# Scale and shift of the feed-forward inputs: ScalarE's operation made by GpSimd

**Trace summary.** How to read it: one execution, slowest core, us unless ns; L and a number is a source line. 1 busy time by engine, 2 the same in 40 slices (tenths; PEclk the granted TensorE clock), 3 DMA queues, 4 the chain that set the end, 5 groups by cost and what they waited for, 6 DMA issues and landing times.

```text
span 1589.4 us, 23338 instructions; the slowest of 8 cores (1559.1 to 1589.4 us)
## 1 busy us (share of the span) xinstructions
PE 1351.8 (85%) x8104; PEld 727.8 (46%) x8104; DVE 783.6 (49%) x1248; ACT 540.1 (34%) x940; POOL 39.9 (3%) x73
## 2 busy tenths in 40 slices
PE   1588899446779999999999987788999999999884
PEld 0233465223335555555554444445555555554441
DVE  0244455237675543444444455667544444444476
ACT  1465247436754311111111166776311111111242
POOL 0000000000000000000000000000000000000000
PEclk9867789768889999999999998889999999999997
DMA  8920767656001362643404100000830303000033
GB/s 151 222 49 3 131 106 135 115 99 106 1 1 18 64 107 54 99 94 60 81 1 80 25 1 1 1 1 1 159 80 1 60 1 60 1 1 1 1 84 129
DMA packets 53472, 94.83 MB, mean 60 GB/s; under 512 B 11632, under 2 KB 45552, under 8 KB 46448
## 3 DMA queue, kind: packets, MB, share of 16 engines
q0 software_dynamic: 17104, 67.69, 24.9%
q1 hardware_dynamic: 36256, 25.64, 6.2%
HBM read 144.11 MB, written 8.39 MB: 96 GB/s over the span
## 4 chain that ended last, share of the span: by engine, by line
PE 66%; DVE 10%; DMA 9%; issue 8%; ACT 6%; SPq 1%; DVEq 0%; ACTq 0%; POOL 0%; POOLq 0%
PE ps L720 18%; PE ps L731 18%; PE ps L746 15%; DMA sb<-adaw 4%; DVE sb L1073 4%; PE ps L680 3%; PE ps L677 3%; DMA sb<-x 2%; PE ps L692 2%; PE ps L661 2%; DVE sb L1021 2%; PE ps L706 2%; ACT sb L882 1%; DMA sb<-w 1%; ACT sb L838 1%
## 5 line engine op out<-in xcount | busy, mean ns | idle before, releaser
L746 PE MATMUL ps<-sb 128*128 128x416 bf16 (+2 forms) x1760 | 354.7, 339 | 38.3 <-DVE sb L1073 38.1
L1073 DVE SCALAR_TENSOR_TENSOR sb<-ps,sb 128x416 f32<-128x416 f32 (+2 forms) x560 | 351.7, 640 | 50.2 <-PE ps L746 17.9
L720 PE MATMUL ps<-sb 128*128 128x416 bf16 (+2 forms) x1760 | 362.5, 348 | 0.0
L731 PE MATMUL ps<-sb 128*128 128x416 bf16 (+2 forms) x1760 | 350.7, 340 | 0.0
L912 ACT ACTIVATE sb<-ps 128x416 f32<-128x416 f32 (+2 forms) x220 | 112.5, 511 | 680.7 <-PE ps L720 680.3
L1067 DVE TENSOR_TENSOR sb<-ps,sb 128x416 bf16<-128x416 f32 (+2 forms) x220 | 128.7, 585 | 428.3 <-PE ps L731 422.3
L746 PEld LDWEIGHTS ps<-sb 128*128 128x128 bf16 x1760 | 166.5, 97 | 186.1 <-issue 63.3
L720 PEld LDWEIGHTS ps<-sb 128*128 128x128 bf16 x1760 | 171.5, 98 | 147.2 <-issue 14.7
L731 PEld LDWEIGHTS ps<-sb 128*128 128x128 bf16 x1760 | 168.4, 96 | 143.8 <-issue 1.7
L838 ACT ACTIVATE sb<-sb 128x416 bf16<-128x416 f32 (+5 forms) x240 | 119.9, 535 | 71.9 <-DVE sb L1073 49.9
L882 ACT ACTIVATE sb<-sb 128x416 bf16<-128x416 f32 (+3 forms) x160 | 113.1, 730 | 74.2 <-DVE sb L1021 74.1
(11 more groups left out here) (60 smaller groups left out, 696.2 us busy)
## 6 DMA issues: line engine op xcount, KB each, us to landing
sb<-adaw POOLq DMA_DIRECT2D x24, 1024.0 KB, 10.2
sb<-wg POOLq DMA_DIRECT2D x8, 1024.0 KB, 10.1
sb<-wu POOLq DMA_DIRECT2D x8, 1024.0 KB, 16.3
sb<-wd POOLq DMA_DIRECT2D x8, 1024.0 KB, 21.8
sb<-x SPq DMA_DIRECT2D x4, 1664.0 KB, 13.1
y<-sb SPq DMA_DIRECT2D x4, 1664.0 KB, 6.6
sb<-w POOLq DMA_DIRECT2D x6, 1024.0 KB, 11.5
sb<-sb SPq DMA_DIRECT2D x64, 65.5 KB, 3.5
```

The lines of the kernel that those rows point to most:

```text
L720: m = e.matmul(cols(pair_banks(s)[0], n), ring[slot_of(L, p)][0][:, kc, fi * 128:(fi + 1) * 128], uv(k, j, kc), start=kc == 0, stop=kc == ...
L731: m = e.matmul(cols(pair_banks(s)[1], n), ring[slot_of(L, p)][1][:, kc, fi * 128:(fi + 1) * 128], uv(k, j, kc), start=kc == 0, stop=kc == ...
L746: m = e.matmul(out_bank(s)[:, :n], ring[slot_of(L, p)][2][:, fi, do * 128:(do + 1) * 128], z[:, fi, :n], start=fi == 0, stop=fi == nf - 1)
L1073: e.scalar_tensor_tensor(xv(k, j, c), cols(out_bank(s), n), gate, xv(k, j, c), ALU.mult, ALU.add).then_inc(dve_x.sem, 1)
```

**Starting point.**

| | before |
|---|---|
| median of 3 runs, us | 1578.12 |
| profiled execution: its own time, us | 1590.95 |
| profiled execution: span of its slowest core, us | 1589.4 |
| granted TensorE clock of that core | 0.926 |
| PE busy, us | 1351.8 |
| DVE busy, us | 783.6 |
| ACT busy, us | 540.1 |
| GpSimd (POOL) busy, us | 39.9 |

**Reference program.**

```python
def rms_norm(x, g):
    y = xf * lax.rsqrt(jnp.mean(xf * xf, axis=-1, keepdims=True) + EPS)
    return (y * g.astype(jnp.float32)).astype(x.dtype)

def modulate(h, shift, scale):
    return h * (1.0 + scale[:, None, :]) + shift[:, None, :]

def swiglu_ffn(h, w_gate, w_up, w_down):
    return (jax.nn.silu(h @ w_gate) * (h @ w_up)) @ w_down

def reference(x, c, ...):
    c_act = jax.nn.silu(c)
    for i in range(DEPTH):
        mod = c_act @ ada_w[i] + ada_b[i]
        sh_m, sc_m, g_m, sh_f, sc_f, g_f = jnp.split(mod, N_ADA, axis=-1)
        h = modulate(rms_norm(x, norm_mix_g[i]), sh_m, sc_m)
        y = conformer_conv(h, ...) if i % 2 == 0 else multiscale_pool(h, ...)
        x = x + (1.0 + g_m)[:, None, :] * y
        h = modulate(rms_norm(x, norm_ffn_g[i]), sh_f, sc_f)
        y = swiglu_ffn(h, w_gate[i], w_up[i], w_down[i])
        x = x + (1.0 + g_f)[:, None, :] * y
    return rms_norm(x, final_g)
```

**Modification.** For `f0` and `f1` (5 tiles x 8 chunks each, 80 steps) the scale and shift is issued on GpSimd as a `tensor_scalar` with multiply and add, with the same input, the same output, and two per-partition scalars. It signals a new semaphore `pool_h`; the gate matmuls and DVE's reuse of `TB` wait on that instead of ACT's `act_tb`. ACT keeps `a1`, `pm` and the LayerNorm.

```diff
--- before.py
+++ after.py
@@ -361,6 +361,7 @@
         ZERO_I = {s: i for i, s in enumerate(ZERO)}
         TBS = of("sc", "ln")
         TBS_I = {s: i for i, s in enumerate(TBS)}
+        FFN_H = [s for s in of("sc") if s[1] in ("f0", "f1")]
         STS = of("st")
         UNITS = []
         for s in of("g"):
@@ -395,7 +396,8 @@
         act_sq = Ev(sem("act_sq"), of("sq"))
         act_mean = Ev(sem("act_mean"), TILES)
         act_rt = Ev(sem("act_rt"), of("rt"))
-        act_tb = Ev(sem("act_tb"), TBS)
+        act_tb = Ev(sem("act_tb"), [s for s in TBS if s not in FFN_H])
+        pool_h = Ev(sem("pool_h"), FFN_H)
         act_sg = Ev(sem("act_sg"), PAIR)
         act_v = Ev(sem("act_v"), of("conv"))
         act_xb = Ev(sem("act_xb"), of("xb"))
@@ -558,6 +560,16 @@
                     e.dma_start(out=d[:, :nf, :],
                                 in_=wd_d[L, :, f0 * D:(f0 + nf) * D].rearrange("p (f c) -> p f c", f=nf)).then_inc(d_rg[2][s], 16)
 
+                def modulated(s):
+                    _, k, j, c = s
+                    n = ncols(k, j)
+                    L = 1 if k == "f1" else 0
+                    e.wait_ge(dve_tb.sem, dve_tb.at[s])
+                    if j == 0 and c == 0:
+                        e.wait_ge(dve_der.sem, dve_der.at[(1, "gf") if L else (0, "ffn")])
+                    e.tensor_scalar(uv(k, j, c), cols(TB[TBS_I[s] % 2], n), DER[:, L, 3, c:c + 1], mod_vec(L, 3)[:, c:c + 1],
+                                    ALU.mult, ALU.add).then_inc(pool_h.sem, 1)
+
                 ada(0)
                 ada(1)
                 e.wait_ge(d_x[0], 16)
@@ -578,6 +590,8 @@
                         w2(s[1])
                     elif s[0] == "wt":
                         weights(s[1], s[2])
+                    elif s in FFN_H:
+                        modulated(s)
                     elif s[0] == "pool":
                         e.wait_ge(pe_out.sem, pe_out.at["dn", 0, NP - 2, NTL - 1, NCH - 1])
                         e.dma_start(out=PW, in_=pw_d.rearrange("p (g k c) -> p g k c", g=4, k=2)).then_inc(d_pw, 16)
@@ -716,7 +730,7 @@
                         e.wait_ge(d_rg[0][slot_of(L, p)], ring_need(L, p))
                     for kc in range(NCH):
                         if p == 0 and fi == 0:
-                            e.wait_ge(act_tb.sem, act_tb.at["sc", k, j, kc])
+                            e.wait_ge(pool_h.sem, pool_h.at["sc", k, j, kc])
                         m = e.matmul(cols(pair_banks(s)[0], n), ring[slot_of(L, p)][0][:, kc, fi * 128:(fi + 1) * 128],
                                      uv(k, j, kc), start=kc == 0, stop=kc == NCH - 1)
                     m.then_inc(pe_g.sem, 1)
@@ -860,14 +874,13 @@
                 def normed(s):
                     _, k, j, c = s
                     n = ncols(k, j)
-                    L = 1 if k in ("pm", "f1") else 0
-                    mix = k in ("a1", "pm")
-                    gm = DER[:, L, 0 if mix else 3, :]
-                    sh = mod_vec(L, 0 if mix else 3)
+                    L = 1 if k == "pm" else 0
+                    gm = DER[:, L, 0, :]
+                    sh = mod_vec(L, 0)
                     e.wait_ge(dve_tb.sem, dve_tb.at[s])
                     a = PH * TB0[j]
                     src = cols(TB[TBS_I[s] % 2], n)
-                    dst = cols(HA[:, c, a:a + n], n) if k == "a1" else uv(k, j, c)
+                    dst = cols(HA[:, c, a:a + n], n)
                     if k == "pm":
                         if c == 0 and j:
                             e.wait_ge(pe_q.sem, pe_q.at["q", j - 1, 3, 1])
@@ -941,11 +954,9 @@
                         square(s)
                     elif s[0] == "rt":
                         root(s)
-                    elif s[0] == "sc":
+                    elif s[0] == "sc" and s[1] in ("a1", "pm"):
                         if s == ("sc", "a1", 0, 0):
                             e.wait_ge(dve_der.sem, dve_der.at[0, "mix"])
-                        if s == ("sc", "f0", 0, 0):
-                            e.wait_ge(dve_der.sem, dve_der.at[0, "ffn"])
                         if s == ("sc", "pm", 0, 0):
                             e.wait_ge(dve_der.sem, dve_der.at[1, "gf"])
                         normed(s)
@@ -1009,7 +1020,11 @@
                 def tb_free(s):
                     i = TBS_I[s]
                     if i >= 2:
-                        e.wait_ge(act_tb.sem, act_tb.at[TBS[i - 2]])
+                        t = TBS[i - 2]
+                        if t in FFN_H:
+                            e.wait_ge(pool_h.sem, pool_h.at[t])
+                        else:
+                            e.wait_ge(act_tb.sem, act_tb.at[t])
                     return TB[i % 2]
 
                 def scaled(s):
```

**Forecast.** Neither stretch was taken as bound by one engine; idle time was a relay between PE, DVE and ACT. From 1578 us, minus 7 for ACT's freed order, plus 4 for buffer returns, came 1575 us, range 1560 to 1595.

**Effect.** New time over old: 1.0053, so slower.

The changed kernel takes 1585.97 us, the median of 7 runs (lowest 1583.10), beside 1577.68 us for the kernel before in as many runs of its own (1575.15 to 1579.12). The ratio is 1.0053, with a 95% interval of 1.0035 to 1.0071: it is slower by 0.35 to 0.71%. Medians here are over all runs of a kernel, while ratios leave out disturbed ones; on the two chips that ran the experiments the kernel before had a median of 1586 us, so only ratios are compared across chips.

What follows compares the result with a forecast made beforehand.

Steps and rivals of the forecast that it cites:

- 58.6 us taken from ACT, little of it on the path: Both feed-forward stretches: 80 ACT operations of 733 ns removed; in the second, L882 has about 7 us of the chain.
- A fifth of ACT's waits for DVE, 7 us, would reach PE: Both stretches: ACT waited 19.3 + 16.8 us for DVE's multiplication; freeing its order wins an estimated 7 us on PE.
- An operation of GpSimd of 0.7 to 1.3 us: Both stretches: assumed length of each of 80 added GpSimd operations, which no profile row showed.
- A twentieth of a microsecond lost on PE for each of 80 chunks, 4 us in all: Both stretches: DVE, in order, can wait for the two buffers GpSimd returns, updates behind it; gives back 4 us.
- GpSimd's weight loads would wait for PE far longer than the chunks hold them: GpSimd's order: its weight loads already wait far longer for PE than the new chunks would hold them; no size given.
- The rival: DVE's two-SBUF-input operations and GpSimd exclude each other: 0.4 us per 80 chunks, 32 us, half on PE, 1594 us; no separate chance.

**Why the direction was wrong.**

The forecast was 1575 us, slightly faster, and 1586 us came; the range reached to 1595.

**The main cause.** DVE's multiplication reads two operands from SBUF, and GpSimd's scale and shift, which reads SBUF too, is held up while it runs. An operation that takes 0.69 us undisturbed takes 1.11 us beside it. There are only two buffers between the two engines, so in the second feed-forward, where a tile's eight chunks come in one burst, DVE gets on by one chunk every 1.03 us where it was 0.87 us. It stands there with the residual updates behind it in its order, and PE waits for those. The second half of the change (the second feed-forward's chunks) costs 6.35 us that way. Three runs carry this: with GpSimd doing only the second feed-forward's chunks the loss is all there (1.0034 of the time before); with four buffers in place of two it is gone (0.9987); and with two buffers, and GpSimd filling with constants for 0.89 us a chunk without reading, it is gone too (0.9972, and 7.7 us less than with the change in the stretch of the pooling mixer).

The Trainium skill, page "SBUF — State Buffer", section "Who interferes with whom", states that a VectorE instruction with two SBUF inputs contends with a GpSimd instruction that reads SBUF, and not with one that only writes it. The trace agrees: 1107 against 684.5 ns for the reading operation, 445 ns with and without for the fill.

**Where the time went.** The stretch from the load of the pooling mixer's weights to the load behind the first piece of the second feed-forward holds all of the second half. "GpSimd fills only" means that it writes constants, once or twice a chunk, and reads nothing. For each kernel the table gives medians over the eight cores of one profiled execution, in us. "Bursts" is the time from the first to the eighth multiplication of DVE, summed over the five tiles; "low clock" is the time in which TensorE was granted 1.2 in place of 2.4 GHz.

| second feed-forward's chunks | bursts | PE waited for DVE | PE waited for ACT | low clock | PE busy | whole stretch |
|---|---|---|---|---|---|---|
| ACT, two buffers (before) | 30.5 | 20.7 | 19.4 | 37.5 | 221.4 | 262.3 |
| GpSimd, two buffers (the change) | 36.2 | 27.0 | 17.6 | 47.8 | 224.1 | 269.4 |
| GpSimd, four buffers | 29.5 | 20.7 | 17.6 | 34.1 | 220.6 | 260.0 |
| ACT, four buffers | 25.4 | 17.9 | 19.5 | 32.4 | 219.0 | 257.0 |
| GpSimd fills only, 0.89 us a chunk, two buffers | 29.4 | 22.0 | 17.6 | 34.1 | 219.3 | 259.6 |
| GpSimd fills only, 0.45 us a chunk, two buffers | 25.4 | 18.4 | 17.6 | 30.7 | 217.1 | 253.5 |

The slower the bursts, the longer the stretch. (It is 7.1 us longer with the change when taken as one; the 6.35 us are the sum of its two parts' medians.) The loss has two parts. PE waited 6.3 us more for DVE and 1.8 us less for ACT, which is 4.5 us of standing still. And the same 1434 matmuls kept PE busy 2.7 us longer, since TensorE spent 10.3 us more at its lower clock level. Two lines show it on the slowest core of each kernel, before and after:

```profile
906.04:1168.15 262.11, 221.24 (x1434) 126.17 (x1432) 159.68 (x257) 154.04 (x270) 4.25 (x8) 0.93 0.16 29
892.85:1163.24 270.39, 225.03 (x1434) 128.05 (x1432) 160.34 (x257) 130.58 (x230) 43.72 (x48) 0.91 0.15 28
```

(Stretch in us; its length; busy us and count of PE, PEld, DVE, ACT, GpSimd; granted clock; DMA.) The clock part is a consequence of the pauses and no cause of its own as far as the table goes: it is gone in every kernel whose bursts are short.

**Point by point.**

- 58.6 us taken from ACT, little of it on the path: right. ACT was busy 49.9 us less, and PE's waits for ACT fell by about 4 us in both halves together.
- A fifth of ACT's waits for DVE, 7 us, would reach PE: too much. PE's waits for ACT fell by 2.2 us in the first half (9.9 to 7.7; by 0.7 to 2.4 us over all executions on record) and by 1.8 us in the second (19.4 to 17.6), and in the second a longer wait for DVE stood behind them.
- An operation of GpSimd of 0.7 to 1.3 us: right, 0.65 to 1.11 us. But the length was taken for a property of the operation, and it depends on what DVE does at the time.
- A twentieth of a microsecond lost on PE for each of 80 chunks, 4 us in all: this is the step that failed. It spread the buffers' return evenly over both halves and gave it less than ACT's relief. In the first half PE's waits for DVE rose by only 0.7 us: the feed-forward's chunks come thinly there, and the other chunks that use the two buffers stayed on ACT (DVE waited 3.8 us for GpSimd in all). Only its last tile has a burst, and the part that holds it took 1.03 us longer. In the second half it is the term that decides: PE's waits for DVE rose by 6.3 us over 40 chunks, 0.16 us each, and the lower clock level added 2.7 us, for which the sum had no term.
- GpSimd's weight loads would wait for PE far longer than the chunks hold them: not for all. One load of the first feed-forward's weights stands behind chunks in GpSimd's order and started 52.7 us after the modulation load ahead of it, where it had been 0.7 us. It cost nothing; PE waited for no load in that stretch.
- The rival, that GpSimd and DVE's operations with two SBUF inputs exclude each other, was the mechanism. Its 0.4 us a chunk was right in size, but on GpSimd's side (0.42 us). DVE's bursts grew by 5.7 us over 40 chunks, 0.14 us each, because ACT's return had not been quick either; and in the first half the slowed operations cost nothing net. So 16 us on PE was too much. The 1594 us also left out the 7 us of ACT's relief, which the forecast's own sum has; with them it would have been 1587 us, and that it would then have met the measured 1586 us is luck: of its two terms, relief was about 4 us and not 7, and loss 7 us of waits and 2.7 us of slower clock and not 16. All ways to slower had 0.38 together, and this one should have had more: DVE's two-input multiplication and GpSimd's operation are a producer and a consumer of the same buffers, so they meet in most chunks.

**What stays open.** The times between fixed points of the work put 4.4 us on the change, and the ratio says 5.5 to 11.2 us (0.35 to 0.71% of 1577.68). Where both kernels do the same, a single execution of each differs from core to core: the first mark of the change's work came after 342 to 371 us before and 344 to 357 us after, and the work between the two halves took 334 to 338 and 334 to 342 us. So one execution of each can't say whether the rest lies there. How the 8.3 us between the medians divide beyond the 4.4 us is not shown. The whole-kernel ratios of the runs with four buffers and with two fills carry the account only in the large (their intervals reach 1.002 and 1.0002); the finer steps rest on the times between marks.

**What to carry to other kernels.**

Before work goes from ScalarE to GpSimd, look at what DVE does at that moment: if it is an operation with two SBUF inputs, price GpSimd's at its own time plus most of DVE's (here 0.69 + 0.42 us), and not at its time alone. Then see whether the buffers between them can take it: where a burst ran through two buffers with an in-order producer, the slower return was passed on to all that stood behind it; where the chunks came thinly it was not. A wait that gets longer is not all loss either: compare when the waiting engine goes on, not how long it stood. The same move can win in one stretch and lose in another, so make it for one stretch at a time; here the first feed-forward alone gave 0.998 of the time before, and four buffers with ACT gave 0.9965.

**What the runs showed of the hardware.**

- GpSimd's `tensor_scalar` with two per-partition scalars, float32 to bfloat16, 128x416: 0.69 us undisturbed, less than ACT's 0.73 us for the same. With four buffers single ones took up to 1.82 us.
- Who is held up does not follow the recorded starts simply. In 224 of 320 cases of the second half GpSimd's operation began about 0.12 us ahead of DVE's multiplication, and yet GpSimd's was the one that took 1.1 us. DVE's multiplication was held up, to as much as 830 ns in place of 582, in the 16 of its 640 operations ahead of which GpSimd's had begun by 0.23 to 0.31 us. DVE's operations with a PSUM operand kept their 0.64 us beside GpSimd.
- GpSimd's fill of 128x416 takes 444 ns for float32 and for bfloat16 alike.
- PE's standing still has an echo in the clock, in both kernels. After the 4.56 us three down matmuls took 1.20 us in place of 0.69 (granted clock 0.50 from 1023.00 to 1024.20 us), and the eight gate matmuls behind them 2.25 us, where the same line took 1.47 us at 1013.97 us (0.64 against 1.00). In the kernel before, the gate matmuls behind the 2.29 us wait ran at 0.50 as well. Over the whole second half the time at the lower level was 37.5 us before and 47.8 us after.
